# Unread identity products on TensorE at stage openings of an eight-core SSD and RWKV-7 step

### Which function is being tuned?

```python
shift1, scale1, gate1, shift2, scale2, gate2 = SiLU(cond) @ w_ada + b_ada
h   = RMSNorm(x) * (1 + scale1) + shift1
P   = h @ w_in                   # columns for both mixers and the merge gates
y_m = Mamba-2 SSD in both directions (depthwise conv, chunked scan, SiLU(z) gate, grouped RMSNorm)
y_r = RWKV-7 time mixing in both directions (token shift, decay, delta-rule state)
x   = x + gate1 * ((sigmoid(G_m) * y_m @ w_m_out + sigmoid(G_r) * y_r @ w_r_out) @ w_o)
x   = x + gate2 * SwiGLU(RMSNorm(x) * (1 + scale2) + shift2)
```

### What does the change do?

`keep_busy` multiplies the identity by itself n times into a PSUM bank, each product as a group of its own, so that the next one overwrites it. Nothing reads the bank before the stage's own products overwrite it. It is called at the beginning of TensorE's program in seven stages (conv 36, dt 14, ssd 14, low 16, wkv 20, wkv_out 16, ffn 24), ahead of its first wait, and twice in the tail of the WKV input stage (26 and 32, the first behind a wait that frees its bank). That is 198 products on each core.

```diff
+def keep_busy(pe, g, bank, n):
+    for _ in range(n):
+        pe.matmul(bank, g.ident, g.ident, start=True, stop=True)
@@ phase_conv
+            keep_busy(pe, g, ps[:, 0, 0:P], 36)
             for n in range(n_tiles):
                 if n < TURNED:
                     pe.wait_ge(weights.low, n + 1)
@@ phase_dt
+            keep_busy(pe, g, pz[:, 0, 0:P], 14)
             pe.wait_ge(w_in, 16)
             for c in range(SLOTS):
                 for k in range(KD):
@@ phase_ssd
+            keep_busy(pe, g, p_far[:, 0, 0:P], 14)
             far(0)
             own_bc(0)
             ada.product(pe, 0)
@@ phase_low
+            keep_busy(pe, g, ps[:, 0, 0:P], 16)
             for m in range(3):
                 n = G_COLS if m == 2 else T
                 pe.wait_ge(w_in[m], 16)
@@ phase_rwkv_in
                     norm(n + 1)
                 if n + 2 < PAIRS:
                     proj(n + 2, 1)
+                if n + 2 == PAIRS:
+                    pe.wait_ge(a_done, 3 * PAIRS - 1)
+                    keep_busy(pe, g, pa[:, (3 * PAIRS - 3) % 4, 0:P], 26)
+            keep_busy(pe, g, pa[:, (3 * PAIRS - 3) % 4, 0:P], 32)
@@ phase_wkv
+            keep_busy(pe, g, ps[:, 0, 0, 0:P], 20)
             for n, key in enumerate(SEQ):
@@ phase_wkv_out
+            keep_busy(pe, g, pg[:, 0, :], 16)
             pe.wait_ge(g_in, 16)
             for j in range(PAIRS):
                 last = pe.matmul(pg[:, j, :], g2[:, P * j:P * j + P], low_g[:, :], start=True, stop=True)
@@ phase_ffn
+            keep_busy(pe, g, pu[:, 0, 0:P], 24)
+
             def turn(n):
                 pe.wait_ge(hidden_done, n + 1)
```

### What does the profiler show before the change?

One profiled execution on the slowest core, in us unless ns is written; L12 is line 12 of the kernel. 1 busy time (PEld: TensorE's weight loads), 2 busy tenths in 40 slices (PEclk: granted clock), 3 DMA queues, 4 the chain that ended last, 5 costly groups with the idle time before them and its releaser, 6 DMA issues. The chain is left out here.

```text
span 1059.5 us, 17425 instructions; the slowest of 8 cores (1041.5 to 1059.5 us)
## 1 busy us (share of the span) xinstructions
PE 843.7 (80%) x7173; PEld 597.4 (56%) x7173; DVE 654.7 (62%) x968; ACT 373.1 (35%) x591; POOL 267.8 (25%) x308
## 2 busy tenths in 40 slices
PE   5859999979497967998991799486878875849995
PEld 2437777874253426776770544454637864328884
DVE  0547888613478874699995778893107353138885
ACT  1053333103333024686781002232413302046773
POOL 0261111000445340536453000592029200000000
PEclk9969999768898879999885678698999887879998
DMA  9623222253675051264416946435420134969980
GB/s 264 212 82 97 80 80 80 60 186 141 209 231 197 20 209 65 96 212 134 152 58 187 353 169 235 161 128 211 169 92 23 63 103 132 320 264 305 335 332 20
DMA packets 53727, 171.30 MB, mean 162 GB/s; under 512 B 3536, under 2 KB 25360, under 8 KB 44688
## 3 DMA queue, kind: packets, MB, share of 16 engines
q1 hardware_dynamic: 51920, 145.02, 41.2%
q10 hardware_dynamic: 1728, 25.17, 6.3%
HBM read 155.99 MB, written 14.19 MB: 161 GB/s over the span
## 5 line engine op out<-in xcount | busy, mean ns | idle before, releaser
L213 DVE TENSOR_TENSOR ff_w_lo<-fu_raw,ff_w_hi 128x2048 fp32r<-128x2048 f32 x33 | 75.4, 2292 | 11.3 <-ACT ff_w_hi L209 11.3
L293 PE MATMUL ada_ps<-ada_w,ada_wide 128*128 128x512 f32 x128 | 62.5, 648 | 23.8 <-DMA ada_w<-in_w_ada 23.8
L136 PE MATMUL cv_ps<-h_hi,cv_w_hi 128*128 128x512 f32 x160 | 65.6, 410 | 12.7 <-POOL h_lo L428 11.3
L209 ACT ACTIVATE ff_w_hi<-fu_raw 128x2048 fp32r<-128x2048 f32 x33 | 63.2, 1917 | 17.4 <-PE ff_pu L2269 12.2
L586 DVE SCALAR_TENSOR_TENSOR cv_acc<-cv_pad,vec,cv_acc 128x512 f32<-128x512 f32 (+1 forms) x96 | 65.7, 684 | 4.0 <-POOL cv_pad L492 1.1
L136 PE MATMUL cv_ps<-h_hi,cv_w_lo 128*128 128x512 f32 x160 | 63.8, 399 | 0.0
L136 PE MATMUL cv_ps<-h_lo,cv_w_hi 128*128 128x512 f32 x160 | 63.4, 397 | 0.0
L293 PEld LDWEIGHTS ada_ps<-ada_w,ada_wide 128*128 128x128 f32 x128 | 26.3, 210 | 56.5 <-issue 52.8
L136 PE MATMUL rw_pa<-h_hi,rw_w_hi 128*128 128x512 f32 x128 | 53.3, 416 | 4.5 <-DVE rw_w_lo L1410 4.5
L136 PE MATMUL rw_pa<-h_hi,rw_w_lo 128*128 128x512 f32 x128 | 52.0, 406 | 0.0
L136 PE MATMUL rw_pa<-h_lo,rw_w_hi 128*128 128x512 f32 x128 | 52.0, 406 | 0.0
(11 more groups left out here) (395 smaller groups left out, 2119.0 us busy)
## 6 DMA issues: line engine op xcount, KB each, us to landing
fu_raw<-in_w_gu SPq DMA_DIRECT2D x22, 1024.0 KB, 12.5
ada_w<-in_w_ada SPq DMA_DIRECT2D x8, 2048.0 KB, 12.9
wk_ring<-in_w_m ACTq DMA_DIRECT2D x8, 2048.0 KB, 9.5
rw_w<-in_w_rkv SPq DMA_DIRECT2D x8, 1664.0 KB, 8.4
cv_w_raw<-in_w_xbc SPq DMA_DIRECT2D x24, 512.0 KB, 3.6
fu_raw<-in_w_down SPq DMA_DIRECT2D x11, 1024.0 KB, 11.4
dt_z_w<-in_w_z SPq DMA_DIRECT2D x4, 2048.0 KB, 13.6
wk_ring<-in_w_ada ACTq DMA_DIRECT2D x4, 2048.0 KB, 8.7
```

The source lines that it names most:

```text
L136: last = pe.matmul(out, a[:, k, :], b[:, k, :], start=(k == 0 and n == 0), stop=(k == KD - 1 and n == len(terms) - 1))
L209: act.activation(hi[:, u % self.SLOTS_HI, :], self.raw[:, u % self.SLOTS_RAW, :], ACT.Copy).then_inc(self.high, 1)
L213: dve.tensor_tensor(lo[:, u % self.SLOTS_HI, :], self.raw[:, u % self.SLOTS_RAW, :], hi[:, u % self.SLOTS_HI, :].bitcast(F32), ALU.subtrac ...
L293: last = pe.matmul(self.ps[:, n % self.banks, :], self.wide[:, k, :], wt[:, k, :], start=(k == 0), stop=(k == KD - 1))
```

### How long did it take before?

| | |
|---|---|
| median of 3 runs | 1061.35 us |
| the profiled execution | 1061.31 us |
| its span on the slowest core (core 1) | 1059.5 us |
| spans of the eight cores | 1041.5 to 1059.5 us |
| mean granted TensorE clock of the cores | 0.869 to 0.897 |
| busy share: TensorE, VectorE, ScalarE, GpSimd | 80%, 62%, 35%, 25% |

### What was predicted before the run?

The forecast took TensorE's products at the half clock at stage openings as the cost: 4 + 2.3 + 1 + 2 + 0.5 = about 10 us, so 1061.3 goes to 1051.5. It predicted 1052 us, between 1043 and 1062.

### What happened to the run time?

The kernel now needs 0.61% less time.

The changed kernel took 1056.32 us (median of 20 runs, 1047.40 to 1095.32); the kernel before, timed beside it, 1063.24 us. The ratio is 0.9939 with a 95% interval of 0.9915 to 0.9963: faster by 0.61%, about 6.5 us (3.9 to 9.0). Executions in which a whole die ran slow are left out of the ratios.

What follows compares the result with a forecast made beforehand.

Steps and rivals of the forecast that it cites:

- The dt term: Dt stage: 32 products at full clock save 6.8 us; late fillers and a clock falling again leave 4 us net.
- The other stages: Openings outside dt: low-rank 2.3 us, output of WKV 1, feed-forward 2, and 0.5 together for the rest.
- low 2.3: Low-rank stage: TensorE starts at 381.5 and is at the half clock until about 387; gain 2.3 us.
- wkv_out 1: Output stage of WKV: first products hidden, but the transposes behind them stand before ScalarE; gain 1 us.
- ffn 2: Feed-forward stage: first twelve products ran cold from 952.74 and TensorE stays busy afterwards; gain 2 us.
- wkv and its neighbour 0.5: WKV opens on loads, and its tail of unread products fits before the barrier; 0.5 us together.
- The convolution, 0 us: Convolution: gives nothing, because from its sixth step TensorE waits for GpSimd's low part anyway.
- A loss from more time at a granted clock of 0.81: Whole kernel: more time at 0.81 makes it slower; the quoted forecast gives only slower, chance 0.09.

### Why was the forecast right in direction and size, and wrong in its terms?

**The main cause.** The change made the kernel 0.61% faster (ratio 0.9939, 0.9915 to 0.9963), and it did so almost wholly in one stage. The dt stage opens with a wait for a load of weights and then runs 32 products with 64 columns each. Before, they ran at a granted clock of 0.50 and took 13.92 us; behind 14 unread identity products, which take 5.0 to 5.9 us and run mostly inside that wait, they ran at 1.00 and took 7.26 us on every core. The stage went from 49.0 to 42.3 us. The experiments were timed later, where the kernel before took about 1076 us instead of 1063, probably on another chip. There, with this call alone, the kernel took 1071.33 us against 1076.65 (ratio 0.9948); with all calls but this one the ratio was 1.0008 (0.9984 to 1.0032). With 5 products instead of 14 the clock was still 0.50 at the first of the stage's own products, these took 13.91 us, and the stage was as long as before. In the trace of the changed kernel the clock rose 3.4 to 5.2 us after the first of the 14 unread products had begun, before the last of them on every core; 13.92 us of the stage's own products without a pause left it at 0.50 in the trace of the kernel before. What makes the difference between the two, no run shows.

**The time, 1052 us with a range of 1043 to 1062: held.** 1056.32 us was measured, 6.9 us less than the kernel before beside it where 10 were forecast. But two errors in the sum in part offset each other, and that is luck: the one term that carried the gain was too small, and the others, which were more than half of the sum, gave the slowest core nothing.

**The dt term, 4 us: too small; 6.7 us was measured.** The forecast took 6.8 us for the 32 products at the full clock, about 1 us off because the unread ones end after the weights have landed, and the rest off because "I expect the clock to fall again on the way". That last step is the one that failed. It was read from the trace of before, where these same products ran for 13.92 us without the clock rising. That they do not raise it says nothing on whether they let it fall. They did not: 1.00 from the first to the last on all eight cores, and 6.66 us less. The other two parts were mis-sized and cancelled each other. The unread products ended 1.8 us after the weights had landed (0.7 to 2.6), so that the stage's own began 1.9 us later than before, 5.3 us after its start instead of 3.4. And the products behind the 32, which had found the half clock for another 2.0 to 5.3 us, now met the full one; that gave back 2.0 us.

**The other stages, 6 us together (low 2.3, wkv_out 1, ffn 2, wkv and its neighbour 0.5): too large; together they moved the slowest core by nothing measurable.** The mechanism is there in the stages. Low took 29.3 us instead of 30.4 on six cores, wkv_out 15.0 instead of 15.6, ffn 111.9 instead of 113.0: about half of what was forecast, for three reasons. First, in the low stage the forecast read one core. Before, that core spent 31.8 us there and had the most to gain, while two others spent 29.0 us. Second, the unread products are a fixed number, and they outlast the wait. On average of the cores the first real product came 1.5 us later in the low stage than before, 0.8 us later in wkv_out and 0.7 us later in the feed-forward stage. There the half clock had cost the first ten products (not twelve, as was forecast) about 2.0 us, 0.43 us from one to the next instead of 0.23; less the 0.7 us, that is close to the 1.1 us by which the stage became shorter. The end of the unread products on an undisturbed core, where the first real one came 7.1 us after the stage's start instead of 6.5 (timeline of TensorE in the changed kernel, core 2):

```profile
934.80 1.06 PE L326 MATMUL ff_pu<-cst 128*128 128x128 f32 x8
935.61 0.47 PE L2286 MATMUL ff_pu<-ff_w_hi,ff_x_hi 128*128 128x512 f32 x1
```

Third, a clock of 0.81 takes it back. In the profiled execution of the changed kernel two cores kept that clock through most of the WKV input stage and took 169.6 us over it instead of about 163, and 32.6 us over the low stage instead of 29.3. In the later runs it lies over 45 to 78 us of the feed-forward stage on every core, and there that stage was no shorter in the three profiles with its 24 unread products (121.4, 120.6 and 121.5 us) than in the three without them (120.5, 121.2 and 121.6). At 0.81 a core spent 71, 64 and 68 us of it with them and 53, 60 and 61 without (means of the eight cores of each profile). About 10 us more at 0.81 would cost 1.8 us (an estimate, 0.19 of that time), as much as the stage could gain. Three profiles against three make it likely, and no more, that the unread products lengthen that state.

**The convolution, 0 us: right.** It got the most products at a stage opening, 36, and stayed within 0.4 us. TensorE of the changed kernel in its first tile (core 4), the first product and one of the later steps:

```profile
67.35 0.48 PE L136 MATMUL cv_ps<-h_hi,cv_w_hi 128*128 128x512 f32 x1
...
74.81 0.50 PE L136 MATMUL cv_ps<-h_hi,cv_w_hi 128*128 128x512 f32 x1 [0.27 <-POOL h_lo L433]
```

The products start at the full clock (0.48 us instead of 0.77 for the first) and 1.4 us later than before, and then wait about 0.27 us at each step for GpSimd, which sets the pace. The 58 products in the tail of the WKV input stage likewise took 14 us off the half clock for nothing: before, TensorE was done 9 to 10 us ahead of the stage's end, VectorE 4 to 5 us, and the last store landed 0.9 us ahead of it.

**A loss from more time at a granted clock of 0.81: not what happened, and not fully settled.** The time fell by 6.9 us with 198 unread products more on each core. The 0.81 appeared on two cores of eight in the traces of the kernel before and of the changed one, 118 and 115 us before, 153 and 156 us after. Before, it began 88 and 100 us into the WKV input stage and cost nothing that can be seen (163.9 and 164.8 us for the stage, where the others took 162.5 to 164.4); after, it began some 115 us earlier, in the low stage, and cost those two cores about 10 us. It varies from one execution to the next: of the 20 timed executions of the changed kernel, 11 have no core with a mean clock under 0.91, and in the other nine the cores under it are not always the same. Whether the change made it longer where it comes, one profile of each cannot tell. The later runs speak against a large effect on the time: 184 products without those of dt cost 0.08%, with an interval up to 0.32%.

**Where the 53 us of half clock went.** Of the 53 us by which a core spent less time at the half clock, 17 are in dt, 14 in the WKV input stage, 7 in conv, and about 5 each in low, wkv_out and ffn (medians of the cores). By the 13.92 us of dt that became 7.26, time at the half clock costs about half of itself (an estimate from that one stage), and only where TensorE is what the stage waits for from there to its end. That leaves 17 / 2 in dt, of which 6.7 showed, as the stage's own products start 1.9 us later, and next to nothing elsewhere.

### What carries over to other kernels?

Filling a wait of TensorE with unread products paid here where its own products followed at once, were many and nothing else ended the stage: 6.7 us in dt, where 13.92 us of them became 7.26. Price each opening by the time of the real products behind it that run at the half clock, halved, and then ask which engine the stage ends on. A long run of busy products at 0.50 in a trace is the place to look; that they did not raise the clock here in 13.92 us at 0.50 did not mean that they lost it, as the same ones kept 1.00 for 7.26 us. Size the filler to end just as the load lands: five products here (2.4 to 2.5 us) left the clock at 0.50, and fourteen (5.0 to 5.9 us) raised it to 1.00 but delayed the stage by 1.9 us. Try each opening by itself, since here one of nine gave all of the gain that could be measured.

### What did the runs show of the hardware that I had not expected?

- 32 f32 products with 64 columns ran back to back for 13.91 or 13.92 us at a granted clock of 0.50 throughout (all eight cores of the kernel before, and of the three kernels in which no unread product or only five stood ahead of them), and the same ones for 7.26 us at 1.00 when the clock had been raised before them. The clock stayed at the level at which they found it, both ways.
- Beside 0.50 and 1.00 the records have a third value, 0.81, that comes on several cores at once. In the traces of the kernel before and of the changed one it held cores 0 and 1 before and cores 4 and 5 after, and no other core of their die. In the trace of the later run with the dt call alone every core had it, for 70 us (cores 6 and 7) to 260 us (core 3) in all. What brings it on, no trace shows.
- The feed-forward stage, with the same instructions, took 113.0 us in the trace of the kernel before, with none of it at 0.81, and 120.5 us in a later run with the dt call alone, with 45 to 62 us of it at 0.81. The two ran probably on two chips, which no run shows.
